# Attention beside a projection: probabilities copied before the weight split, keys shifted by ScalarE, another order of the first output units

## What was changed

Three edits. The keys' two shifted halves are copied by ACT instead of by DMAs. `copy_probs(q)` goes from ACT's slot 10 + 2q, after that slot's split, to slot 9 + 2q, behind `softmax_exp` and `attended`, and so ahead of the cross terms and of the split of slot 10 + 2q. The output projection's first units visit pairs 0, 2, 3, 1 instead of 0, 1, 2, 3, and the waits for the banks go with them.

```diff
@@ out_unit
-            return (u // 2, 2 + u % 2) if u < 8 else (u % 4, (u - 8) // 4)
+            return ((0, 2, 3, 1)[u // 2], 2 + u % 2) if u < 8 else (u % 4, (u - 8) // 4)
@@ tensor: scores
-                    pe.wait_ge(kd_loaded, 32)
+                    pe.wait_ge(kd_moved, 2)
@@ tensor: the output projection's first 16 units
                 if u == 2:
+                    pe.wait_ge(gates_sg, LC)
+                if u == 4:
+                    pe.wait_ge(p_copied, LC)
+                    pe.wait_ge(a2_ready, LC)
+                if u == 6:
                     pe.wait_ge(pair_read, P_OUT)
-                if u == 4:
-                    pe.wait_ge(gates_sg, LC)
-                if u == 6:
-                    pe.wait_ge(p_copied, LC)
@@ scalar: beside
-                    act.dma_start(kd[64:P, 0, :], kvT[0:64, 0, :]).then_inc(kd_loaded, 16)
-                    act.dma_start(kd[0:64, 1, :], kvT[64:P, 0, :]).then_inc(kd_loaded, 16)
+                    fn(kd[64:P, 0, :], kvT[0:64, 0, :], ACT.Copy).then_inc(kd_moved, 1)
+                    fn(kd[0:64, 1, :], kvT[64:P, 0, :], ACT.Copy).then_inc(kd_moved, 1)
                 i, odd = divmod(n - ATT0, 2)
                 if odd and 0 <= i < LC:
                     softmax_exp(i)
-                if not odd and 0 <= i - 2 < LC:
-                    copy_probs(i - 2)
                 if odd and 0 <= i - 2 < LC:
                     attended(i - 2)
+                if odd and 0 <= i - 1 < LC:
+                    copy_probs(i - 1)
```

More of the change, by code:

```diff
@@ L247, in trunk_kernel @@
         wax_loaded = sem("wax_loaded")
-        kd_loaded = sem("kd_loaded")
+        kd_moved = sem("kd_moved")
         landed = [sem(f"landed{s}") for s in range(NU)]
```

## The computation

```
h = rmsnorm(x); proj = h @ w_in                    # 2048 x 3328 columns: LRU branch, gate, q, k, v
y_lru = rg_lru(conv(x_br)) * gelu(gate_br)
s = q_chunk . k_band / 8                            # 16 query heads, 2 key heads, chunks of 64 frames,
p = exp(s - max) / (sum + exp(sink - max))          # each sees itself and the chunk before
y_att = p @ v_band
x = x + concat(y_lru, y_att) @ w_out                # 2048 x 2048
```

## Baseline

| | us |
|---|---|
| median of 3 runs (range) | 2068.28 (2065.79 to 2068.45) |
| the profiled execution, time | 2067.37 |
| its span | 2065.6 |
| PE busy in the span | 2020.5 (98%) |
| DVE / ACT / POOL busy | 1338.9 / 938.5 / 687.3 |
| mean granted clock of TensorE | 0.992 of full speed |

### One profiled run, no edit

The page is one execution under the profiler, slowest core; times in us unless marked ns, Lnnn a source line. Parts: engine busy times, 40 slices in busy tenths (PEclk is TensorE's granted clock), DMA queues, the critical chain, the costliest instruction groups (busy, mean ns, idle before and its releaser), DMA issues.

```text
span 2065.6 us, 36697 instructions
## 1 busy us (share of the span) xinstructions
PE 2020.5 (98%) x13462; PEld 1743.0 (84%) x13462; DVE 1338.9 (65%) x1470; ACT 938.5 (45%) x1244; POOL 687.3 (33%) x894
## 2 busy tenths in 40 slices
PE   8999989999999999999989999999999999999998
PEld 7778878888888888888878888888888888888887
DVE  6885777755765676566558666676556556655653
ACT  6446644443444444444542444444444444444443
POOL 3582268988677777430335201100000000000000
PEclk9999999999999999999989999999999999999999
DMA  7544666576666667676878555565565665556563
GB/s 217 177 122 133 175 182 195 187 227 197 206 203 215 204 197 226 198 251 201 293 217 265 161 188 183 170 196 186 186 187 176 193 188 184 184 186 189 175 194 130
DMA packets 374599, 399.95 MB, mean 194 GB/s; under 512 B 23152, under 2 KB 367488, under 8 KB 370400
## 3 DMA queue, kind: packets, MB, share of 16 engines
q1 hardware_dynamic: 366912, 371.77, 57.6%
q0 software_dynamic: 5216, 24.52, 4.0%
q10 hardware_dynamic: 2368, 2.24, 0.3%
HBM read 371.87 MB, written 25.17 MB: 192 GB/s over the span
## 4 chain that ended last, share of the span: by engine, by line
PE 89%; DVE 5%; ACT 3%; DMA 2%; issue 1%; DVEq 0%; ACTq 0%; POOL 0%
PE ps L638 54%; PE ps L640 27%; DVE Wl L1395 2%; PE px L938 1%; DMA raw<-in_w_out_e_dram 1%; PE px L861 1%; ACT Wh L1031 1%; PE px L920 1%; PE ps L968 1%; ACT pb L1111 0%; PE ps L609 0%; PE px L933 0%; PE px L774 0%; DVE cross L1466 0%; PE ps L970 0%
## 5 line engine op out<-in xcount | busy, mean ns | idle before, releaser
L638 PE MATMUL ps<-A,Wh 128*128 128x512 f32 x5024 | 1770.3, 400 | 7.2 <-DVE Wl L1395 6.6
L640 PE MATMUL ps<-A,Wl 128*128 128x256 f32 x5024 | 1361.7, 281 | 0.0
L1395 DVE TENSOR_TENSOR Wl<-raw,Wh 128x1024 fp32r<-128x1024 f32 x660 | 841.9, 1288 | 570.7 <-ACT Wh L1031 563.5
L638 PEld LDWEIGHTS ps<-A,Wh 128*128 128x128 f32 x5024 | 928.2, 188 | 217.2 <-issue 5.7
L1031 ACT ACTIVATE Wh<-raw 128x1024 fp32r<-128x1024 f32 x660 | 688.9, 1057 | 727.4 <-PE ps L640 457.0
L640 PEld LDWEIGHTS ps<-A,Wl 128*128 128x128 f32 x5024 | 950.6, 189 | 29.2
L1227 ACT ACTIVATE A<-cross 128x512 f32 (+1 forms) x64 | 40.4, 632 | 205.7 <-DVE cross L1718 205.7
L1885 POOL TENSOR_TENSOR sq<-xT 128x512 f32 (+1 forms) x23 | 31.9, 1386 | 288.8 <-DVE xT L1805 154.3
L1466 DVE TENSOR_TENSOR cross<-ps,cross 128x512 f32<-128x512 f32 x161 | 109.9, 683 | 18.8 <-ACT cross L1036 18.5
L1036 ACT ACTIVATE cross<-ps 128x512 f32<-128x512 f32 x163 | 94.8, 582 | 14.8 <-PE ps L638 10.1
L1721 DVE TENSOR_TENSOR A<-cross,A 128x512 f32 (+1 forms) x64 | 47.3, 739 | 57.4 <-ACT A L1227 57.4
(11 more groups left out here) (330 smaller groups left out, 1394.3 us busy)
## 6 DMA issues: line engine op xcount, KB each, us to landing
raw<-in_w_up_dram SPq DMA_DIRECT2D x256, 512.0 KB, 3.8
raw<-in_w_down_dram SPq DMA_DIRECT2D x256, 512.0 KB, 4.4
raw<-in_w_glu_dram SPq DMA_DIRECT2D x64, 512.0 KB, 4.3
raw<-in_w_in_e_dram SPq DMA_DIRECT2D x52, 512.0 KB, 4.0
raw<-in_w_out_e_dram SPq DMA_DIRECT2D x32, 512.0 KB, 3.6
s_params<-stg POOLq DMA_DIRECT2D x16, 1024.0 KB, 5.4
slot<-s_params SPq DMA_DIRECT2D x13, 1024.0 KB, 6.8
slot_last<-s_params SPq DMA_DIRECT2D x3, 1024.0 KB, 7.2
```

The source lines that it names most:

```text
L638: wide = lambda: mm(ps[:, b + t, :], Wh[:, s, c, cols], A[:, k, :], start=(n == 0), stop=(n == KC - 1))
L640: half = lambda: mm(ps[:, b + t, 0:L], Wl[:, s, c, cols], A[:, k, 0:L], start=False, stop=False)
L1395: tt(Wl[:, s], raw[:, s], Wh[:, s].bitcast(F32), ALU.subtract).then_inc(lo_split, 1)
```

## Forecast, written ahead of the run

The prediction took the ACT-DVE loop to bound the attention and DVE the output projection; -0.9 + 3.2 + 0.4 + 0 + 0.6 = +3.3 us on 2068.28 gave 2071.6 us, range 2067.0 to 2074.0.

## On the chip

New time over old: 1.0018, so close to no change.

The changed kernel takes 2071.14 us (median of 20 runs, 2067.55 to 2075.71) against 2067.16 us (median of 20, 2063.11 to 2070.03) before: a ratio of 1.0018, 95% interval 1.0012 to 1.0024, so 2.5 to 5.0 us slower. The forecast was +3.3 us, and 2071.6 us in all.

What follows compares the result with a forecast made beforehand.

Steps and rivals of the forecast that it cites:

- Keys, -0.9: Before the first scores: ACT's copies end PE's wait for the keys' transfer, and the loop moves too; -0.9 us.
- Copies, +3.2: In the attention's ACT-DVE loop: the copy lengthens each of six turns by 0.53 us until exp(7); +3.2 us.
- the port, +0.4: DVE and POOL exclude one another: later splits cost 0 to +1.4 us, norm(0) saves up to 1.0; taken as +0.4.
- rival 2: In the attention loop: the longer turn is absorbed where DVE would wait for POOL anyway; about 2068 us, 13%.
- Output order, 0: Output projection: the 1.40 us wait before unit 2 goes, 1.1 us comes at unit 8; gain 0.
- Clock, +0.6 of 0 to 1.7: At the first gate: PE's clock may fall after a wait of about 2.4 us; 0 to 1.7 us, taken as 0.6.
- Rival 1: PE sets the pace after all: all three targeted waits go and nothing replaces them; -4.5 us, 2063.8, 7%.
- Rival 3: Everything at its upper end: port term +1.4, clock falls in full at the first gate; +5.4 us, 2073.7, 25%.

Runs made afterwards that it cites:

- keys_only: The kernel before with only the keys edit: ACT copies the keys' shifted halves instead of DMAs; 2065.75 us, ratio 0.9992 to before.
- copies_only: The kernel before with only the second edit: the probabilities' copies ahead of the cross terms and the split; 2071.00 us, ratio 1.0018 to before.
- behind_cross: The changed kernel with the copy between cross terms and split in turns that end a pair; 2069.04 us, ratio 1.0005 to before.
- attended_first: The changed kernel with DVE's norm, maximum and attended ahead of its split, and ACT's attended ahead of the exponentials; 2062.59 us, ratio 0.9976 to before.
- order_only: The kernel before with only the third edit: the output projection's first units visit pairs 0, 2, 3, 1; 2066.51 us, ratio 0.9998 to before.
- norm_first: The kernel before with keys by ACT and DVE's softmax_norm and softmax_max ahead of its split; 2062.85 us, ratio 0.9976 to before.
- early_attended: The kernel before with keys by ACT and ACT's attended ahead of the exponentials; 2064.34 us, ratio 0.9989 to before.

## Afterwards

### Why the prediction was right

The sum was +3.3 us, the runs gave +4.0 by the medians (2.5 to 5.0 by the interval), and the attention stretch of the profiles +4.04. The time itself, 2071.14 against 2071.6 forecast, looks closer than the sum was: the base of the forecast, a median of three runs, lay 1.1 us above that of the twenty, and this was luck. By its own steps:

- **Keys, -0.9.** Measured -1.1 (keys_only, exp(1) 1.12 us earlier, the same in the changed kernel). It is the 0.87 us of the wait and 0.2 more, which appear between exp(0) and exp(1), where DVE and POOL take turns at the port; which of their instructions gave it is not shown. The price of the two copies was put at 0.6 to 1.0 us and is 0.86. The figure of the Trainium skill (DMA: Bandwidth & Descriptors, anatomy of one DMA), stated for another issuing path, by which this edit would have been worth nothing, does not hold for these transfers.
- **Copies, +3.2, and the port, +0.4.** Together the six turns became 3.60 us longer in the changed kernel and 3.77 in copies_only. The parts came out otherwise than the sum had them: 0.51 us in each of three pair-end turns (expected 0.53), 1.02 us in turns 3 and 5 (expected 0.53 to 1.0, so at the upper end), and 0.01 us in turn 1 (0.17 in copies_only), which I had counted with 0.53. There it was absorbed, as rival 2 said of all turns: before, DVE's split at 123.06 and the norm's first instruction behind it stood at the port and took 1.57 and 1.25 us; coming later, they take 1.29 and 1.00. The errors cancel, and that 3.2 + 0.4 met 3.60 so well is luck; the prediction had no way to tell which turns would absorb the delay and which would double it. The mechanism by which 0.53 becomes 1.02 is the one described: in the changed kernel POOL's instruction of 141.03 starts before DVE's split of 141.29 and DVE stands behind it:

```profile
141.03 1.04 POOL L1978 TENSOR_TENSOR sq<-xb,pcol 128x512 f32<-128x512 f32 x1
```
```profile
141.29 1.86 DVE L1396 TENSOR_TENSOR Wl<-raw,Wh 128x1024 fp32r<-128x1024 f32 x1 [1.04 <-ACT Wh L1032]
```

  The wait for ACT's split doubled from 0.53 us to 1.04 us, and the split itself takes 1.86 instead of 1.30 us. POOL's instruction, which the earlier trace rows had at 1.91 us, is over in 1.04 (the prediction had put it at 0.9 unhindered). Turn 5 shows the same: the wait is 1.04 us and the split takes 1.87. The lock as the Trainium skill states it (SBUF — State Buffer, two separate sides) fits every one of these rows. The sum until exp(7) was +2.7 forecast, +2.49 measured.
- **Output order, 0.** Measured 0.01 us to unit 10; the wait before unit 8 was forecast at 1.1 us and is 0.91.
- **Clock, +0.6 of 0 to 1.7.** It fell in full, +1.5 us. This is the term of the sum that was mis-sized, and the largest part of the difference to 4.0. The wait itself was forecast at 2.4 us and is 2.16. At the first gate it fell in the two profiles with a wait of 2.16 and 2.15 us (this one and copies_only) and not in those with 1.76 and 1.69 us (behind_cross, attended_first). But order_only had 2.15 us before L751 without a fall and copies_only 1.95 us there with one, so these runs do not show what decides it, and the prediction's wide range was as much as could be said. Behind the gaps of 1.40 and 1.45 us of before, which the earlier trace rows do not cover, the granted clock is 1.00 (213 to 219 and 285 to 291 us), as the prediction says.

Rival 1 (PE sets the pace, -4.5) is refuted by copies_only, where PE's waits for the copies shrank to 0.8 us and the kernel got slower; by order_only, where PE lost 1.7 us less to the clock than in before and nothing came earlier; and by keys_only, where those waits were longer and the stretch shorter. Its condition, though, is real: with the convolution cut, PE has the pace and the same edits cost far less, 0.35 us in the stretch. Rival 3's direction, the clock in full, came true for its clock part; its port part only for two turns.

### What to carry to other kernels

A wait on the busiest engine is worth something only if that engine closes the loop behind it. Before moving an instruction ahead of another to shorten such a wait, ask who waits for the one it is moved past: here 0.53 us on an engine with half its time free, put ahead of what DVE needed next, cost 3.6 us in six turns (nothing in one, 0.5 to 1.0 in the others), and PE's wait came back elsewhere. The cure was on the loop itself: taking DVE's split out of it made the stretch 3.9 us shorter (norm_first against keys_only), where the three edits aimed at PE's waits made it 4.0 longer.

### What was not expected of the hardware

- A delay does not pass the port between DVE and POOL unchanged, since each stands until the other's instruction is over. A delay of 0.53 us on ACT became 0.01 (0.17 in copies_only), 0.51 or 1.02 us, and a saving of 0.27 us became 0 or 0.27. Where the delay doubled (turns 3 and 5 of the changed kernel) and where the saving was lost (turn 3 of early_attended), POOL had begun an instruction when DVE's split came.
- The granted clock fell to its lower level after single waits of PE of 1.95, 2.05, 2.15 and 2.16 us, and the fall cost 1.5 us where PE was the bound and nothing where it was not; with matmuls on constants in the wait it stayed up. It did not fall after a wait of 2.15 us in order_only, at the place where it fell after 2.05 in before. Of two profiles with the same wait before L761, 1.63 us in keys_only and 1.64 us in early_attended, it fell in the second alone (0.76 at 125 to 131 us). So the length of the wait does not decide by itself, and two executions of the same PE instructions can differ.
- ACT copies 64x256 from one half of the partitions to the other in 0.42 us; the two DMAs that did the same needed 3.56 us from the second's issue to its landing.
